# Four of eleven down-projection chunks as seven block products instead of eight

## The diff under test

In chunks 1, 3, 5 and 7 of each down projection the 2x2 blocks of the hidden values and of the weights are multiplied by the Winograd form of Strassen's scheme: seven products, four of them with sums of blocks on each side. GpSimd makes four sums of hidden blocks (128x128) and four of weight blocks (128x512) per such chunk, in fp32; the sums of weights fill a ring slot of their own, with no load, so that a down stage has 15 slots. ScalarE and VectorE split both kinds of sums. The products go to PSUM banks 0 to 3 as well as 4 to 7, and `products_out` adds them to the residual `X` once, while chunk 8 is multiplied. Of the first slot of such a chunk only 1536 of 2048 columns are split. The weight blocks are reordered on the host.

```diff
+SEVEN = (1, 3, 5, 7)
...
+def place(g):
+    return g + sum(x < g for x in SEVEN)
+def last_of(g):
+    return place(g) + (g in SEVEN)
+SLOTS = ND + NS
...
+SUMS = [C_DN[f] + place(g) + 1 for f in range(2) for g in SEVEN]
+SKIP = {C_DN[f] + place(g): BANK for f in range(2) for g in SEVEN}
...
+                    if c - RING in SKIP:
+                        sp.wait_ge(w_sum, 4 * sums_before(c - RING + 1))
...
+                def seven(g):
+                    j, c = SEVEN.index(g), C_DN[f] + place(g)
+                    first, last = j == 0, j == NS - 1
+                    if first:
+                        pe.wait_ge(gu_read, NG * (f + 1))
+                    def given(k, t):
+                        col = (k * NT + t) * P
+                        return hth[:, g % HTS, col:col + P], htl[:, g % HTS, col:col + P]
+                    def summed(i):
+                        at = (slice(None), i // 2, slice((i % 2) * P, (i % 2 + 1) * P))
+                        return sums_hi[j][at], sums_lo[j][at]
+                    def product(bank, x, c, i, start, stop):
+                        w = slice(i * BANK, (i + 1) * BANK)
+                        return three(ps[:, bank, :], *x, whi[:, c % RING, w], wlo[:, c % RING, w], start, stop)
+                    take(c)
+                    product(0, given(0, 0), c, 1, first, last)
+                    product(DOWN, given(1, 0), c, 2, False, False)
+                    pe.wait_ge(ss_lo, NS * f + j + 1)
+                    product(DOWN + 2, summed(3), c, 3, False, False).then_inc(chunk_used, 1)
+                    take(c + 1)
+                    product(1, summed(0), c + 1, 0, first, last)
+                    product(2, summed(1), c + 1, 1, first, last)
+                    product(3, summed(2), c + 1, 2, first, last)
+                    product(DOWN + 1, given(1, 1), c + 1, 3, False, False).then_inc(chunk_used, 1)
...
-                    take(C_DN[f] + g)
-                    if g < ND - 1:
+                    take(C_DN[f] + place(g))
+                    if g in SEVEN:
+                        seven(g)
+                    elif g < ND - 1:
...
                 def hidden_hi(g):
                     if g >= HTS:
-                        act.wait_ge(chunk_used, C_DN[f] + g - HTS + 1)
+                        act.wait_ge(chunk_used, C_DN[f] + last_of(g - HTS) + 1)
...
+                def input_sums_hi(j):
+                    act.wait_ge(s_sum, 4 * (NS * f + j + 1))
+                    if j == 0:
+                        act.wait_ge(chunk_used, C_DN[f])
+                    act.activation(sums_hi[j], s_sums[:, j, :].rearrange("p (k s) -> p k s", k=2), ACT.Copy).then_inc(ss_hi, 1)
+                input_sums_hi(0)
                 for g in range(ND - 1):
                     if g + HTS < ND:
                         hidden_hi(g + HTS)
-                    hi(C_DN[f] + g + RING)
+                    if g in SEVEN:
+                        hi(C_DN[f] + place(g) + RING)
+                        if g < SEVEN[-1]:
+                            input_sums_hi(SEVEN.index(g) + 1)
+                    if g == SEVEN[-1] + 1:
+                        act.wait_ge(chunk_used, C_DN[f] + last_of(SEVEN[-1]) + 1)
+                        act.activation(part_sum, ps[:, 0, :], ACT.Copy).then_inc(p1_copied, 1)
+                    hi(C_DN[f] + last_of(g) + RING)
 
...
+            def input_sums(f, j):
+                g = SEVEN[j]
+                (a11, a21), (a12, a22) = ([h_sb[:, 2 * g + k, t * P:(t + 1) * P] for t in range(NT)] for k in range(2))
+                s1, s2, s3, s4 = (s_sums[:, j, i * P:(i + 1) * P] for i in range(4))
+                before = 4 * (NS * f + j)
+                pool.wait_ge(h_done, NG * f + 2 * g + 2)
+                pool.tensor_tensor(s1, a21, a22, ALU.add).then_inc(s_sum, 1)
+                pool.tensor_tensor(s3, a11, a21, ALU.subtract).then_inc(s_sum, 1)
+                pool.wait_ge(s_sum, before + 1)
+                pool.tensor_tensor(s2, s1, a11, ALU.subtract).then_inc(s_sum, 1)
+                pool.wait_ge(s_sum, before + 3)
+                pool.tensor_tensor(s4, a12, s2, ALU.subtract).then_inc(s_sum, 1)
+            def weight_sums(f, j):
+                c = C_DN[f] + place(SEVEN[j])
+                b12, b11, b21, b22 = (raw[:, c % RING, i * BANK:(i + 1) * BANK] for i in range(4))
+                t1, t2, t3, t4 = (raw[:, (c + 1) % RING, i * BANK:(i + 1) * BANK] for i in range(4))
+                before = 4 * (NS * f + j)
+                pool.wait_ge(raw_landed[c % RING], landings(c))
+                pool.wait_ge(lo_ready, c + 1 - RING + 1)
+                if before:
+                    pool.wait_ge(w_sum, before)
+                pool.tensor_tensor(t1, b12, b11, ALU.subtract).then_inc(w_sum, 1)
+                pool.tensor_tensor(t3, b22, b12, ALU.subtract).then_inc(w_sum, 1)
+                pool.wait_ge(w_sum, before + 1)
+                pool.tensor_tensor(t2, b22, t1, ALU.subtract).then_inc(w_sum, 1)
+                pool.wait_ge(w_sum, before + 3)
+                pool.tensor_tensor(t4, b21, t2, ALU.subtract).then_inc(w_sum, 1)
+            def sums(f):
+                for j in range(NS):
+                    input_sums(f, j)
+                for j in range(NS):
+                    weight_sums(f, j)
+            sums(0)
+            for c in (C_WOUT + 1, C_WOUT + 2):
+                lo(c)
+            sums(1)
...
+                def input_sums_lo(j):
+                    dve.wait_ge(ss_hi, NS * f + j + 1)
+                    dve.tensor_tensor(sums_lo[j], s_sums[:, j, :].rearrange("p (k s) -> p k s", k=2), sums_hi[j].bitcast(F32), ALU.subtract).then_inc(ss_lo, 1)
+                def half(t, nb, p):
+                    x = X[:, t, nb * BANK:(nb + 1) * BANK]
+                    return dve.scalar_tensor_tensor(out=x, in0=p, scalar=0.5, in1=x, op0=ALU.mult, op1=ALU.add)
+                def joined(p):
+                    dve.tensor_tensor(part_sum, ps[:, p, :], part_sum, ALU.add).then_inc(p_sum, 1)
+                    n_joined[0] += 1
+                    dve.wait_ge(p_sum, n_joined[0])
+                n_joined = [4 * f]
+                def products_out():
+                    if f == 0:
+                        for t in range(NT):
+                            dve.wait_ge(x_landed[t], 16)
+                    dve.wait_ge(chunk_used, C_DN[f] + last_of(SEVEN[-1]) + 1)
+                    half(1, 1, ps[:, 1, :])
+                    dve.wait_ge(p1_copied, f + 1)
+                    half(0, 0, ps[:, 0, :])
+                    joined(2)
+                    half(0, 1, part_sum).then_inc(p_sum, 1)
+                    n_joined[0] += 1
+                    dve.wait_ge(p_sum, n_joined[0])
+                    half(0, 1, ps[:, 1, :])
+                    joined(3)
+                    half(1, 0, part_sum)
+                    half(1, 1, part_sum).then_inc(p_sum, 1)
+                    n_joined[0] += 1
+                    dve.wait_ge(p_sum, n_joined[0])
+                input_sums_lo(0)
                 for g in range(ND - 2):
                     if g + HTS < ND:
                         hidden_lo(g + HTS)
-                    lo(C_DN[f] + g + RING)
+                    if g in SEVEN:
+                        lo(C_DN[f] + place(g) + RING)
+                        if g < SEVEN[-1]:
+                            input_sums_lo(SEVEN.index(g) + 1)
+                    if g == SEVEN[-1] + 1:
+                        products_out()
+                    lo(C_DN[f] + last_of(g) + RING)
```

More of the change, by code:

```diff
@@ L44 @@
 ND = FF // (2 * P)
+SEVEN = (1, 3, 5, 7)
+NS = len(SEVEN)
+def place(g):
[3 more added lines that the diff above has]
+SLOTS = ND + NS
 C_GU = [0, 0]
@@ L50 @@
 C_DN[0] = C_GU[0] + NG
-C_WIN = C_DN[0] + ND
+C_WIN = C_DN[0] + SLOTS
 C_WOUT = C_WIN + 8
@@ L54 @@
 C_DN[1] = C_GU[1] + NG
-C_FG = C_DN[1] + ND
+C_FG = C_DN[1] + SLOTS
 C_FQK = C_FG + 4
@@ L64, with landings, sums_before @@
 N_CHUNKS = C_DO + 4
+SUMS = [C_DN[f] + place(g) + 1 for f in range(2) for g in SEVEN]
+SKIP = {C_DN[f] + place(g): BANK for f in range(2) for g in SEVEN}
+def landings(c):
+    return 16 * sum(x not in SUMS for x in range(c % RING, c + 1, RING))
+def sums_before(c):
+    return sum(x <= c for x in SUMS)
 DOWN, ROW = 4, 7
@@ L175, in build @@
         idle = XN[:, 1, 0:P]
+        s_sums = XN[:, :, :].rearrange("p t n -> p (t n)").rearrange("p (j n) -> p j n", j=4)
+        sums_hi = [xt[:, 2 * j:2 * j + 2, 0, :] for j in range(NS)]
+        sums_lo = [xt[:, 2 * j:2 * j + 2, 1, :] for j in range(NS)]
+        part_sum = view(work, NG * S, BANK)
         qkn = XN[:, :, :].rearrange("p t (n c) -> p n t c", n=2)
@@ L295, in build @@
         cross_copied = sem("cross_copied")
+        w_sum, s_sum = sem("w_sum"), sem("s_sum")
+        ss_hi, ss_lo, p1_copied, p_sum = sem("ss_hi"), sem("ss_lo"), sem("p1_copied"), sem("p_sum")
         SCALE1 = DH1 ** -0.5
@@ L351, in _ @@
             for i in range(ND):
-                chunk(C_DN[0] + i, a["dn0"][i])
```

(45 more changed lines are left out.)

## The computation

```python
def swiglu_ffn(x, w_gate, w_up, w_down):
    return (jax.nn.silu(x @ w_gate) * (x @ w_up)) @ w_down
...
        x = x + 0.5 * swiglu_ffn(rmsnorm(x, ffn1_norm[l]), ffn1_w_gate[l], ffn1_w_up[l], ffn1_w_down[l])
        x = x + hybrid_mixer(rmsnorm(x, mix_norm[l]), w_in[l], q_norm[l], k_norm[l], rel_bias[l],
                             pool_w[l], pool_scale[l], w_out[l])
        x = x + 0.5 * swiglu_ffn(rmsnorm(x, ffn2_norm[l]), ffn2_w_gate[l], ffn2_w_up[l], ffn2_w_down[l])
```

## Where the time went without the edit

| what | value |
|---|---|
| median of three runs | 709.56 us |
| span of the profiled execution | 707.5 us |
| busy share: TensorE, VectorE, ScalarE, GpSimd | 99%, 68%, 53%, 8% |
| `wlo` by VectorE, 128x2048 (L1512) | 2314 ns each |
| `whi` by ScalarE, 128x2048 (L1079) | 1908 ns each |
| `wlo` by GpSimd, mostly 128x2048 (L1465) | 4560 ns each |
| a weight load by DMA, 1 MB (`in_dn`) | 4.7 us to landing |
| first down stage | 129 to 190 us of the span, granted clock 1.00 |
| second down stage | 396 to 458 us of the span, granted clock 1.00 |

### Profiler output for the unedited kernel

One profiled execution on the slowest core, in us unless ns is written; L12 is line 12 of the kernel. 1 busy time (PEld: TensorE's weight loads), 2 busy tenths in 40 slices (PEclk: granted clock), 3 DMA queues, 4 the chain that ended last, 5 costly groups with the idle time before them and its releaser, 6 DMA issues.

```text
span 707.5 us, 9725 instructions
## 1 busy us (share of the span) xinstructions
PE 698.6 (99%) x3728; PEld 595.1 (84%) x3728; DVE 480.1 (68%) x724; ACT 378.4 (53%) x517; POOL 54.4 (8%) x32
## 2 busy tenths in 40 slices
PE   9999999999999999999999999999999999999995
PEld 8888888888888788888888888888888888888884
DVE  6797777755476556777677755566763738898756
ACT  7865445544377655744455544477444534675450
POOL 0000000000000400000000000000006172130001
PEclk9999999999999999999999999999999999999998
DMA  9997545555355323755555556446573183444001
GB/s 343 359 353 256 199 178 178 188 209 197 119 196 220 120 86 132 261 206 178 178 185 202 200 214 219 171 137 220 193 256 142 39 318 125 174 147 151 1 1 59
DMA packets 21107, 129.33 MB, mean 183 GB/s; under 512 B 2504, under 2 KB 3664, under 8 KB 6864
## 3 DMA queue, kind: packets, MB, share of 16 engines
q1 hardware_dynamic: 19728, 127.51, 50.0%
q10 hardware_dynamic: 1344, 1.34, 0.6%
HBM read 127.79 MB, written 1.06 MB: 182 GB/s over the span
## 4 chain that ended last, share of the span: by engine, by line
PE 98%; DVE 1%; DMA 1%; ACT 0%; issue 0%; ACTq 0%
PE ps L439 24%; PE ps L404 16%; PE ps L406 16%; PE ps L405 16%; PE ps L445 13%; PE ps L424 1%; PE ps L584 1%; PE ps L653 1%; PE ps L1005 1%; PE ps L824 1%; PE ps L458 1%; PE ps L428 1%; PE ps L600 1%; DMA raw<-in_first 1%; PE ps L708 1%; PE ps L709 1%
## 5 line engine op out<-in xcount | busy, mean ns | idle before, releaser
L1512 DVE TENSOR_TENSOR wlo<-raw,whi 128x2048 fp32r<-128x2048 f32 x69 | 159.1, 2314 | 41.1 <-ACT whi L1079 40.9
L439 PE MATMUL ps<-xt,whi 128*128 128x512 f32 x752 | 180.1, 391 | 0.0
L1079 ACT ACTIVATE whi<-raw 128x2048 fp32r<-128x2048 f32 x78 | 148.6, 1908 | 45.3 <-PE ps L406 42.1
L439 PEld LDWEIGHTS ps<-xt,whi 128*128 128x128 f32 x752 | 138.1, 188 | 26.7
L404 PE MATMUL ps<-whi,xt 128*128 128x512 f32 (+1 forms) x304 | 121.7, 400 | 0.1
L406 PE MATMUL ps<-whi,xt 128*128 128x512 f32 (+1 forms) x304 | 117.0, 385 | 0.0
L405 PE MATMUL ps<-wlo,xt 128*128 128x512 f32 (+1 forms) x304 | 116.7, 384 | 0.0
L445 PEld LDWEIGHTS ps<-xt,wlo 128*128 128x128 f32 x752 | 96.4, 191 | 3.7
L445 PE MATMUL ps<-xt,wlo 128*128 128x256 f32 x752 | 97.5, 283 | 0.0
L1465 POOL TENSOR_TENSOR wlo<-raw,whi 128x2048 fp32r<-128x2048 f32 (+1 forms) x9 | 41.0, 4560 | 550.3 <-ACT whi L1079 550.3
L1123 ACT ACTIVATE work<-ps 128x512 f32<-128x512 f32 x44 | 26.2, 597 | 95.8 <-PE ps L439 95.5
(11 more groups left out here) (235 smaller groups left out, 694.9 us busy)
## 6 DMA issues: line engine op xcount, KB each, us to landing
raw<-in_gu SPq DMA_DIRECT2D x41, 1024.0 KB, 4.8
raw<-in_dn SPq DMA_DIRECT2D x22, 1024.0 KB, 4.7
raw<-in_win SPq DMA_DIRECT2D x8, 1024.0 KB, 4.7
raw<-in_fqk SPq DMA_DIRECT2D x8, 1024.0 KB, 4.8
raw<-in_wout SPq DMA_DIRECT2D x4, 1024.0 KB, 4.9
raw<-in_fg SPq DMA_DIRECT2D x4, 1024.0 KB, 4.8
raw<-in_fv SPq DMA_DIRECT2D x4, 1024.0 KB, 4.8
raw<-in_fo SPq DMA_DIRECT2D x4, 1024.0 KB, 4.8
```

What stands on the lines that cost most here:

```text
L439: return pe.matmul(ps[:, banks[u], :], wh[:, k * S + u * P:k * S + (u + 1) * P], x, start=k == 0, stop=k == KD - 1)
L1079: act.activation(whi[:, c % RING, 0:n], raw[:, c % RING, 0:n], ACT.Copy).then_inc(hi_ready, 1)
L1512: dve.tensor_tensor(wlo[:, c % RING, 0:n], raw[:, c % RING, 0:n], whi[:, c % RING, 0:n].bitcast(F32), ALU.subtract).then_inc(lo_ready, 1)
```

## On the chip

The kernel now needs 0.69% more time.

The changed kernel takes 713.68 us (median of four, 711.58 to 716.76) against 709.3 us for the kernel before on the same chip: a ratio of 1.0069, 95% interval 1.005 to 1.0088. The four times are 711.58, 711.84, 715.53 and 716.76 us, so the median lies in a gap between two pairs. The profiled execution has a span of 709.8 us against 707.5 us before; its own time is 711.58 us, the lowest of the four.

The account below looks back on a forecast made before the run. TensorE was taken to bound both down stages (98% of the chain). From 709.56 us, 5.4 us of matmuls were subtracted and 2 us of waits added: 706.2 us, range 703.8 to 709.6.

Parts of the forecast that it names:

- The saving: Both down stages: eight chunks lose three matmuls each, 24 x 0.227 = 5.4 us less, if TensorE never waits.
- The mechanism: Seven-product chunks: GpSimd and VectorE seem not to run side by side, so TensorE waits 2 us in all.
- one meeting of the two engines: Earlier profile: a GpSimd operation of 0.45 us took 2.04 us on meeting VectorE's split, ending just after it.
- a wait of about 1 us at one or two chunks per feed-forward: Down stages: a GpSimd sum of 1.1 us ahead of each split uses up the input-sum split's 1.2 us; 2 us.
- A weight sum: Seven-product chunk: four GpSimd sums of 512 columns, about a quarter of 4560 ns each, 4.6 us together.
- the sums for the first two seven-product chunks: GpSimd: these can be made ahead in the gate-up stage; those of the last two fall among the splits.
- 13 us of work in 10.2 us: Plain plus seven-product chunk: VectorE's 8.4 us and GpSimd's 4.6 us share TensorE's 45 x 0.227 = 10.2 us.
- The final additions: End of down stages: eight additions of about 0.7 us fit beside chunks 8 to 10.
- The other side: Down stages: GpSimd and VectorE alternate fully, giving about 712 us; slower by over 0.3% had chance 0.11.
- the slack of some 10 us: Slower case: taken off about 18 us of TensorE waits, set against 5.4 us saved, to reach about 712 us.

## Review

### Why the prediction was wrong

The forecast was 706.2 us (703.8 to 709.6) and faster; measured were 713.68 us against 709.3 us, and 711.92 us against 709.16 us on a second chip.

**The saving was right.** Three matmuls fewer in each of eight chunks were to give 24 x 0.227 = 5.4 us. With GpSimd's weight sums cut to 8 columns and VectorE's final additions left out the kernel took 703.65 us against 709.12 us, 5.5 us less. The granted clock stayed 1.00 in both down stages of the changed kernel's profiled execution, as assumed.

**The mechanism was right, its size was wrong: this is the step that failed.** The forecast read from one meeting of the two engines that GpSimd and VectorE don't run side by side, and allowed "a wait of about 1 us at one or two chunks per feed-forward, 2 us in all". The profiled execution lost 7.7 us in place of these 2: its span is 709.8 us against 707.5 - 5.4 = 702.1 us.

The main cause of the slower time is the exclusion: GpSimd's fp32 sums of weight blocks read SBUF, and a VectorE subtraction of two SBUF operands that meets one waits for it, so that 2.29 us became up to 3.38 us. In the first down stage VectorE was busy for 57.59 us, and with the sums cut to 8 columns of 512 for 47.50 us, with the same splits. TensorE lost 1.2, 0.4 and 0.8 us at three of the four seven-product chunks of the first stage, waiting for VectorE's split of the input sums. With the small sums these waits were gone in both stages, and the kernel took 705.71 us in place of 711.92 us on the same chip. With writes of zeros by GpSimd instead, busy 6.1 us per chunk but reading almost nothing, it took 705.26 us. The Trainium skill (SBUF — State Buffer, Who interferes with whom) says that a VectorE instruction with two SBUF inputs contends with a GpSimd instruction that reads SBUF, and not with one that only writes it. These two runs agree.

The summed slots also came late, which could have been the cause in place of VectorE. ScalarE waited 1.76 us for the last of them in the first down stage; but it had rounded it at 166.19 us, and VectorE, still behind with earlier work, came to it only at 166.37 us.

**Two terms of the sum were too small.** A weight sum was put at 1.14 us, a quarter of the 4560 ns of a 2048-column subtraction. It took 1.3 us at its quickest and 1.9 us on average in the first feed-forward (30.6 us for 16), its own waits for VectorE included. And the sums for the first two seven-product chunks were held to be free because they could be made in the gate-up stage. They were made there (the last ended 1 us into the down stage), and they made VectorE late: its last subtraction ahead of the first split of input sums began at 133.85 us, against 131.88 us with the small sums. So the wait came already at the first such chunk, in every feed-forward. The forecast's own count, 13 us of work in 10.2 us, already had an excess of 2.8 us in each pair of chunks, and it booked 1 us at one or two of them. When the split of the input sums was moved a chunk earlier, the waits moved to the weight splits and to the end of the stage, and the kernel took 711.13 us, with the span of the profiled execution unchanged at 709.8 us: with VectorE that full, order alone gained nothing that stands out from the spread.

**The final additions did not fit for free.** They were said to fit beside chunks 8 to 10. They ran there, but a weight split then came behind them and ahead of the residual, and TensorE waited 0.8 us at the end of each stage. The sum had this term at nothing; leaving the additions out, on top of the small weight sums, took the kernel from 705.71 to 703.65 us, 2.1 us.

**The other side was named and underrated.** About 712 us by alternation of the two engines was given as the strongest way to a slower kernel, with a chance of 0.11 of slower by over 0.3%. That number came near, but in part by luck: the slack of some 10 us in its working came from no row. Of the 7.7 us lost in the profiled execution about 2 us are by the additions and the rest, 5.7 us, by the sums.

**What stays open.** Of 14 times of the changed kernel eight lie at 710.8 to 712.0 us, and six at 714.9 to 716.8 us with a mean granted clock of 0.994 to 0.996 (0.997 to 0.999 in the eight). No trace is of the upper group. None of the 12 times of the three kernels without the full sums, nor the ten of the kernel before with unused sums, shows a step of that size; with the split a chunk earlier the ten times lie between 709.4 and 713.0 us without such a gap. The kernel before ran in 708.6 us at a clock of 0.996, so a mean clock of 0.996 alone isn't the cause. The cause is not known. These executions lift the medians; the profiled one, without them, is 2.3 us slower than before.

### What to carry to other kernels

Work moved to an idle GpSimd isn't free where VectorE subtracts or adds pairs of SBUF tensors: count the sums in VectorE's time, and compare that total with the time the bottleneck engine leaves, chunk by chunk. Here the sums added 10 us to VectorE's 47.5 us in a stage of some 60 us. As many unused sums cost nothing (709.13 against 709.16 us) in the kernel before, whose VectorE was busy for 33.6 of 60.8 us in that stage. Trading 5.4 us of matmuls for splits and sums pays only where those have that slack.

A stretched instruction is not a wait in the profile: it shows as a longer mean time (0.69 us became 1.23 us), and busy time grows with it. Compare the mean times of the same shape before and after, and not the busy share alone.

### What the runs showed of the hardware that was not expected

- The exclusion goes by reading. GpSimd's writes of 128x2048 fp32 (5.56 us for three) left VectorE's two-input subtraction at 2.29 us; GpSimd's sums of 128x512 stretched it to 3.38 us.
- The exclusion holds both engines up. Even a sum of 8 columns took 0.20 us alone, and 2.29 us when it began just behind a weight split of VectorE. Timeline of the kernel with the small sums:

```profile
152.22 0.20 POOL L1580 TENSOR_TENSOR raw<-raw 128x8 f32<-128x8 f32 x1
152.38 2.29 POOL L1582 TENSOR_TENSOR raw<-raw 128x8 f32<-128x8 f32 x1
152.32 2.29 DVE L1642 TENSOR_TENSOR wlo<-raw,whi 128x2048 fp32r<-128x2048 f32 x1 [1.11 <-ACT whi L1152]
```

- VectorE operations with one operand in PSUM kept their 0.69 us beside GpSimd's sums, as the first operation below shows; the second has both in SBUF. Timeline of the changed kernel, beside a GpSimd sum from 112.47 to 115.70 us:

```profile
114.46 0.68 DVE L1683 TENSOR_TENSOR work<-ps,work 128x512 f32<-128x512 f32 x1
...
115.17 1.07 DVE L1689 TENSOR_TENSOR work<-work 128x512 f32<-128x512 f32 x1
```
